# Prompt attention in 20 larger items, with the compressed branch of all heads in one pass

**Profiler page.** One profiled execution on the slowest core, in us unless ns is written; L12 is line 12 of the kernel. 1 busy time (PEld: TensorE's weight loads), 2 busy tenths in 40 slices (PEclk: granted clock), 3 DMA queues, 4 the chain that ended last, 5 costly groups with the idle time before them and its releaser, 6 DMA issues. The chain is left out here.

```text
span 2729.2 us, 44531 instructions
## 1 busy us (share of the span) xinstructions
PE 2652.5 (97%) x17721; PEld 2553.6 (94%) x17721; DVE 1579.2 (58%) x1787; ACT 396.4 (15%) x961; POOL 613.6 (22%) x474
## 2 busy tenths in 40 slices
PE   8999999999999999999997999799999999999997
PEld 7999999899999979999985788799999999999996
DVE  4556555455655675766436566755555565565566
ACT  2000000111000033221114453311000000000002
POOL 1320330133023302542122001333023103302331
PEclk9999999999999999999986999999999999999998
DMA  7566555455655535466544312355565455455542
GB/s 205 151 152 174 144 144 154 128 154 153 170 153 142 143 87 147 131 158 184 146 124 115 101 47 77 94 153 144 139 164 154 130 162 154 134 155 158 145 136 81
DMA packets 736197, 381.07 MB, mean 140 GB/s; under 512 B 66338, under 2 KB 730786, under 8 KB 735858
## 3 DMA queue, kind: packets, MB, share of 16 engines
q1 hardware_dynamic: 717328, 372.29, 49.8%
q10 hardware_dynamic: 18786, 7.67, 1.4%
HBM read 370.60 MB, written 13.38 MB: 141 GB/s over the span
## 5 line engine op out<-in xcount | busy, mean ns | idle before, releaser
L340 PE MATMUL bank<-xh_before,wh_before 128*128 128x320 f32 x1408 | 436.7, 310 | 2.1 <-ACT proj L599 2.1
L341 PE MATMUL bank<-xl_before,wh_before 128*128 128x320 f32 x1408 | 435.9, 310 | 0.0
L342 PE MATMUL bank<-xh_before,wl_before 128*128 128x320 f32 x1408 | 435.8, 310 | 0.0
L340 PE MATMUL bank<-xh_after,wh_after 128*128 128x320 f32 x1376 | 426.0, 310 | 3.3 <-DVE wl_after L377 3.3
L341 PE MATMUL bank<-xl_after,wh_after 128*128 128x320 f32 x1376 | 425.9, 310 | 0.0
L342 PE MATMUL bank<-xh_after,wl_after 128*128 128x320 f32 x1376 | 425.8, 309 | 0.0
L631 POOL TENSOR_TENSOR proj<-proj 128x320 f32<-128x320 f32 x88 | 126.3, 1435 | 1293.8 <-ACT proj L601 1293.8
L375 DVE CAST wh_before<-raw 128x2048 fp32r<-128x2048 f32 (+1 forms) x152 | 164.5, 1083 | 312.6 <-PE bank L342 309.1
L377 DVE TENSOR_TENSOR wl_after<-raw,wh_after 128x2048 fp32r<-128x2048 f32 (+1 forms) x152 | 337.8, 2222 | 5.6 <-ACT wh_after L608 0.4
L377 DVE TENSOR_TENSOR wl_before<-raw,wh_before 128x2048 fp32r<-128x2048 f32 (+1 forms) x152 | 337.7, 2222 | 5.2
L375 DVE CAST wh_after<-raw 128x2048 fp32r<-128x2048 f32 (+1 forms) x151 | 163.9, 1086 | 283.6 <-PE bank L342 282.3
(11 more groups left out here) (281 smaller groups left out, 4731.7 us busy)
## 6 DMA issues: line engine op xcount, KB each, us to landing
raw<-in_w_ffn_in SPq DMA_DIRECT2D x176, 1024.0 KB, 5.7
raw<-in_w_ffn_out SPq DMA_DIRECT2D x128, 704.0 KB, 4.7
half_raw<-in_w_in SPq DMA_DIRECT2D x72, 512.0 KB, 3.9
half_raw<-in_w_in SPq DMA_DIRECT2D x32, 256.0 KB, 3.7
out_raw<-in_w_out SPq DMA_DIRECT2D x16, 512.0 KB, 4.0
out_raw<-in_w_out SPq DMA_DIRECT2D x64, 128.0 KB, 3.0
proj<-in_cache_cmp_kv ACTq DMA_DIRECT2D x64, 64.0 KB, 4.4
state<-in_state_gla SPq DMA_DIRECT2D x4, 1024.0 KB, 6.0
```

The lines of the kernel that those rows point to most:

```text
L340: pe.matmul(out, L.wh[a][:, w], hi[:, k], start=(k == 0), stop=False)
L341: pe.matmul(out, L.wh[a][:, w], lo[:, k], start=False, stop=False)
L342: last = pe.matmul(out, L.wl[a][:, w], hi[:, k], start=False, stop=(k == nk - 1))
```

**Starting point.**

| what | value |
|---|---|
| time, median of 3 runs | 2727.85 us (2726.91 to 2732.07) |
| span of the profiled execution | 2729.2 us |
| TensorE busy | 2652.5 us (97%) |
| VectorE busy | 1579.2 us (58%) |
| ScalarE busy | 396.4 us (15%) |
| GpSimd busy | 613.6 us (22%) |
| first attention matmul of the prompt | 1431.0 us |
| first unit of the output projection | 1471.2 us |
| last first-half unit done, second half starts | 1673.4 us |
| TensorE busy from 1430 to 1470 us | 3.29 + 3.96 + 7.12 + 8.23 of 40 us, at a granted clock of 0.77, 0.50, 0.50, 0.50 |

**Reference program.**

```python
q = rope(heads(nq, NSA_HEADS), qpos).reshape(B, T, NSA_KV, NSA_GROUP, NSA_HD)
...
k_cmp = compress(cmp_all[:, :, 0], cmp_pos[0], cmp_w1[0], cmp_w2[0])
v_cmp = compress(cmp_all[:, :, 1], cmp_pos[1], cmp_w1[1], cmp_w2[1])
o_c, p_c = cmp_attention(q, k_cmp, v_cmp, qpos)
...
o_s = sel_attention(q, qpos, idx, ok, slc_all[:, :, 0], slc_all[:, :, 1], n_sel)
...
o_w = window_attention(q, qpos, win_all[:, :, 0], win_all[:, :, 1], win_pos)
g = jax.nn.sigmoid(ng.reshape(B, T, NSA_KV, NSA_GROUP, 3).astype(f32))
o_n = g[..., 0:1] * o_c + g[..., 1:2] * o_s + g[..., 2:3] * o_w
mix = jnp.concatenate([o_g.reshape(B, T, GLA_WIDTH), o_n.reshape(B, T, NSA_WIDTH)], axis=-1)
return mix @ w_out, ...
```

**Patch.** The 32 prompt items become 12. A first-tile item holds two query groups of two key/value heads (four heads, eight pieces of 128 keys), a second-tile item one group of two heads (four pieces of 256 keys). The matmuls of the two heads alternate between the two halves of the rows, and write to two banks; value products alternate between the two halves of the output partitions and take both groups of a first-tile item at once. The mask is added in place in PSUM, only on the last 128 keys of a piece, and the exponential reads PSUM. The weights are applied by one multiplication over all pieces. The compressed branch of the prompt is scored for all 16 heads ahead of the items, its softmax is made in one pass, it is turned by four transposes, and it enters each item's output by one matmul per group against a block of values. Sequence items keep their compressed branch. The lag falls from three items to two, and turning, units and key turning are placed anew. Past value buffers fall from five to four, and unused helpers and semaphores are removed.

```diff
--- before.py
+++ after.py
-    LAG = 3
+    LAG = 2
...
-    PR = [at(f"probs{i}", M_X0 + 2176 * i, [P, 2, GW]) for i in range(RING)]
-    S = [at(f"scores{i}", M_X0 + 2176 * (RING + i), [P, 2, GW]) for i in range(2)]
...
-    items = [(p, a, g, qt) for qt in range(2) for p in range(2) for g in range(G) for a in range(2)]
-
-    FIRST, EVERY = 10, 3
-    for b in range(NB):
-        items.insert(FIRST + EVERY * b, None)
-    seq = {FIRST + EVERY * b: b for b in range(NB)}
...
+    first = [(p, (g, g + 1), 0) for p in range(2) for g in (0, 2)]
+    second = [(p, (g,), 1) for p in range(2) for g in range(G)]
+    items = first[0:3] + [0, first[3], 1]
+    for b in range(2, NB):
+        items += [second[b - 2], b]
+    items += second[6:8]
...
-    UNIT_AT = {5 + 2 * n: n for n in range(KD)}
-    SPLIT_AT = {2: 0, 3: 1, 4: 2, NI + LAG: KD + 1}
-    SPLIT_AT.update({at - 2: n for at, n in UNIT_AT.items() if n >= 3})
-    SPLIT_AT[NI + LAG - 1] = KD
-    AT_GLA = 2
...
+    unit_step = [s for s in range(2, NI + LAG) if s not in (8, 12, 16, 18)]
+    assert len(unit_step) == KD
+    UNIT_AT = {s: n for n, s in enumerate(unit_step)}
+    SPLIT_AT = {max(s - 2, 0) if n != 1 else 1: n for n, s in enumerate(unit_step)}
+    SPLIT_AT[NI + LAG - 2], SPLIT_AT[NI + LAG - 1] = KD, KD + 1
+    assert sorted(SPLIT_AT.values()) == list(range(KD + 2))
+    V_AT = {0: (0, 1), 1: (2, 3)}
+    unit_bank = lambda j: 7 if j < KD or j % 2 else 0
+    KEYS_AT = {at_item[b] - 2: b for b in range(NB)}
+
...
             def scores(i):
 
                 if i >= 2:
-                    pe.wait_ge(masked, 2 * (i - 1))
-                main, small = bank[i % 2], bank[2]
-                if i == 0:
-                    pe.wait_ge(k_done, 1)
+                    pe.wait_ge(exped, i - 1)
+                elif i == 0:
+                    pe.wait_ge(own_done, 2)
+                else:
+                    pe.wait_ge(c_masked, 4)
+                b0 = i % 2 * 2
                 if i not in seq:
-                    p, a, g, qt = items[i]
-                    w = width(i)
-                    r = slice(a * HD, (a + 1) * HD)
-                    qT = proj[r, T_NQ + 4 * p + g, qt * P:(qt + 1) * P]
+                    p, gs, qt = items[i]
+                    w = piece(i)
                     for n in range(2):
-                        pe.matmul(main[:, n * w:(n + 1) * w], qT, proj[r, T_KV + 4 + 4 * n + p, 0:w],
-                                  start=True, stop=True)
-                    if i:
-                        pe.wait_ge(masked, 2 * i)
-                    pe.matmul(small[:, 32:48], qT, k_cmp[r, NB, p], start=True, stop=True).then_inc(scored, 1)
+                        for j, g in enumerate(gs):
+                            for a in range(2):
+                                r = slice(a * HD, (a + 1) * HD)
+                                c = (n * len(gs) + j) * w
+                                mm = pe.matmul(bank[b0 + a][:, c:c + w], proj[r, T_NQ + 4 * p + g, qt * P:(qt + 1) * P],
+                                               proj[r, T_KV + 4 + 4 * n + p, 0:w], start=True, stop=True)
+                    mm.then_inc(scored, 1)
                     return
...
+                if x == "cmp":
+                    pe.wait_ge(c_weighed, 1)
+                    pe.wait_ge(o_done, 2)
+                    for n in range(4):
+                        mm = pe.transpose(bank[4][0:NCH, n * P:(n + 1) * P],
+                                          C[:, n * 2 * G:(n + 1) * 2 * G].rearrange("p h n -> p (h n)"), ident)
+                    mm.then_inc(turned, 1)
...
+                    p, gs, qt = items[i]
+                    for j, g in enumerate(gs):
+                        pe.matmul(o_bank[:, j * P:(j + 1) * P], v_block[0:NCH, p, g], CT[0:NCH, qt * 2 + p],
+                                  start=(j == 0), stop=False, skip_group_check=True)
                     for n in range(2):
-                        for c in range(chunks):
-                            at = (3 + 2 * n) * 256 + kv * HD
-                            pe.matmul(o, L.kv_tok[:, c, at:at + HD], pt[:, chunks * n + c],
-                                      start=(n == 0 and c == 0), stop=False)
-                    pe.matmul(o, v_small[64:80, NB, kv * HD:(kv + 1) * HD], pt[64:80, 4],
-                              start=False, stop=True).then_inc(out_ready, 1)
+                        for c in range(qt + 1):
+                            for a in range(2):
+                                o = o_bank[a * HD:(a + 1) * HD, 0:len(gs) * P]
+                                at = (3 + 2 * n) * 256 + (2 * p + a) * HD
+                                k = 4 * a + 2 * n + c
+                                mm = pe.matmul(o, L.kv_tok[:, c, at:at + HD],
+                                               pt[:, k:k + len(gs)].rearrange("p j q -> p (j q)"),
+                                               start=False, stop=(n == 1 and c == qt), skip_group_check=True)
+                    mm.then_inc(out_ready, 1)
...
+            pe.wait_ge(k_done, 1)
+            for qt in range(2):
+                for p in range(2):
+                    for g in range(G):
+                        for a in range(2):
+                            r, c = slice(a * HD, (a + 1) * HD), ((qt * 2 + p) * G + g) * NC
+                            mm = pe.matmul(bank[2 + a][:, c:c + NC], proj[r, T_NQ + 4 * p + g, qt * P:(qt + 1) * P],
+                                           k_cmp[r, NB, p, 0:NC], start=True, stop=True)
+            mm.then_inc(c_scored, 1)
...
+                    m, edge = pieces(i), main(i)[:, :, piece(i) - P:piece(i)]
+                    dve.tensor_tensor(edge, edge, L.cst[:, K_CAUSAL:K_CAUSAL + P].unsqueeze(1).to_broadcast([P, m, P]),
+                                      ALU.add).then_inc(masked, 2)
+                    dve.wait_ge(masked, 2 * i + 2)
+                    dve.tensor_reduce(st[:, 0, 0:m], main(i), AX.X, ALU.max).then_inc(maxed, 2)
...
+                dve.reciprocal(st[:, 4, 0:m], st[:, 2, 0:m]).then_inc(summed, 1)
+                dve.wait_ge(summed, 3 * k + 1)
+                for a in range(2):
+                    dve.tensor_tensor(st[:, 3, a * m // 2:(a + 1) * m // 2].rearrange("p (n j) -> p n j", n=2),
+                                      st[:, 4, a * m // 2:(a + 1) * m // 2].rearrange("p (n j) -> p n j", n=2),
+                                      gt[:, h + a * G:h + a * G + g, 1:3].rearrange("p j n -> p n j"), ALU.mult
+                                      ).then_inc(summed, 1)
+                dve.wait_ge(summed, 3 * k + 3)
+                dve.tensor_tensor(ring(k), ring(k), st[:, 3, 0:m].unsqueeze(2).to_broadcast([P, m, piece(k)]), ALU.mult
+                                  ).then_inc(weighed, 1)
...
+            def cmp_weights():
+
+
+                top, low, total, share = (c_stat[:, n] for n in range(4))
+                wide = lambda v: v.unsqueeze(2).to_broadcast([P, 32, NC])
+                dve.wait_ge(c_masked, 4)
+                dve.tensor_reduce(top, C[:], AX.X, ALU.max).then_inc(c_step, 1)
+                dve.wait_ge(c_step, 1)
+                dve.tensor_scalar(low, top, FLOOR, None, ALU.max).then_inc(c_step, 1)
+                dve.wait_ge(c_step, 2)
+                dve.tensor_tensor(C[:], C[:], wide(low), ALU.subtract).then_inc(c_step, 1)
+
+                dve.wait_ge(c_exped, 1)
+                dve.tensor_reduce(total, C[:], AX.X, ALU.add).then_inc(c_step, 1)
+                dve.wait_ge(c_step, 4)
+                dve.tensor_scalar(share, total, 0.5, None, ALU.max).then_inc(c_step, 1)
+                dve.wait_ge(c_step, 5)
+                dve.reciprocal(top, share).then_inc(c_step, 1)
+                dve.wait_ge(c_step, 6)
+                dve.tensor_tensor(low.rearrange("p (t h) -> p t h", t=2), top.rearrange("p (t h) -> p t h", t=2),
+                                  L.gate_tok[:, 0:2].rearrange("p t (h r) -> p t h r", r=3)[:, :, :, 0], ALU.mult
+                                  ).then_inc(c_step, 1)
+                dve.wait_ge(c_step, 7)
+                dve.tensor_tensor(C[:], C[:], wide(low), ALU.mult).then_inc(c_weighed, 1)
...
+                for n in range(pieces(i)):
+                    last = act.activation(ring(i)[:, n], main(i)[:, n], ACT.Exp, scale=sl, bias=st[:, 1, n:n + 1],
+                                          accum_out=st[:, 2, n:n + 1])
+                last.then_inc(exped, 1)
```

More of the change, by code:

```diff
@@ L176, in build @@
         L.sem, L.at = sem, at
-        L.bank = [ctx.enter_context(nc.psum_tensor(f"bank{i}", [P, 512], F32)) for i in range(8)]
+        L.banks = ctx.enter_context(nc.psum_tensor("banks", [P, 8, 512], F32))
+        L.bank = [L.banks[:, i] for i in range(8)]
         L.cst = at("cst", M_CST, [P, K_ALL])
@@ L196, in build @@
         L.taken = [sem(f"taken{a}") for a in range(2)]
-        L.added = [sem(f"added{a}") for a in range(2)]
         L.hidden_made = sem("hidden_made")
```

(219 more changed lines are left out.)

315 lines of the change are left out of this document (118 added, 197 removed).

**Forecast.** The prediction took TensorE to bound the kernel where the change acts. Gains of 15 us (compressed pass), 15 us (overlap) and 2 us (waits) took 32 us off 2728, giving 2696 us, range 2675 to 2718.

**After the run.** The kernel now needs 2.4% less time.

The kernel takes 2662.4 us after the change (median of 4 runs, 2661.33 to 2665.63) against 2729.96 us before (2726.91 to 2732.32): 68 us less by the medians. The ratio of all the runs compared is 0.9762, 95% interval 0.9750 to 0.9773, which makes it 2.4% or 65 us, give or take 3 us. The predicted range ended at 2675 us. The profiled execution after has a span of 2659.2 us (before 2729.2).

A forecast was written before the change was run, and what follows sets the result against it.

The forecast's parts named there:

- its sum: Whole kernel: 15 us from the compressed pass, 15 from overlap, 2 from waits, 32 us off 2728.
- the start stays as long: Start, 1430 to 1470 us: about as long, with compressed softmax and eight gating products still ahead of the first projection unit.
- TensorE bounds the attention: Between 1480 and 1673 us: TensorE busy 186.14 of 193 us, so time follows removed matmuls if VectorE and ScalarE keep up.
- One pass instead of a compressed branch in each item: 32 prompt items: 28.5 us of compressed branch on TensorE replaced by about 13 us of matmuls and transposes, net gain 15 us.
- Scores and value products gain 15 us: Prompt items: alternating halves save 12 and 14 us at full overlap, nothing without; a bit over half taken, 15 us.
- Turning was taken as unchanged: Turning of probabilities in the prompt items: no gain counted for it in the sum.
- The units were taken as unchanged too: Units of the output projection: no gain counted for them in the sum.
- waits give back 2 us: TensorE's waits for turned keys: may give back 2 us.
- The feared other side: 20 coarse TensorE steps: 2 us lost in each and clock falling to half cost over 40 us, about 2738 us; slower 0.07.
- three terms of 15, 15 and 2 us: Attention: net gain of the compressed pass, overlap of scores and value products, and fewer waits for turned keys.

**Why the prediction was wrong.**

The main cause of the measured outcome is that TensorE, which set the pace of the attention, had about 50 us less to work through. Priced at the full clock, the prompt's items fell from 16 x 2.39 + 16 x 3.53 = 95 us to 4 x 3.4 + 8 x 3.2 = 39 us, and 9 us of compressed scoring, values and turning were added ahead of them, 47 us less. With the items that ran at the half clock, scores, values, compressed branch and turning together fell from 109 to 58 us (table). It got there by three means: compressed columns gathered over the heads (about 18 us), two heads' matmuls running at the same time on the two halves of the array (16 to 20 us), and larger batches (13 us by the table, of which an estimated 3 us are the clock: three value batches and three turnings of the first items ran at the half clock before, and cost 2.6 us more than their likes later). The first was shown by leaving the branch out of both kernels, which saved 30 and 12 us. The second was shown by putting both heads' scores and value products on one half, which took 2678.5 us against 2662.4. The third is read from the timelines alone; no run changed the batch size by itself.

The step of the prediction that failed is its sum. It gave scores and values 15 us for the overlap alone, where they gained 28 us, 8 of them in larger batches without any overlap; it put turning (5 us) and the units (5 us) at nothing; and it held that the start stays as long, where it became 4.5 us shorter (41.4 us before, 36.9 after) as TensorE's waits in it shrank.

The table gives TensorE's time from the first attention matmul (at 1429.8 us before, 1425.3 us after; the first is one for compressed values) to the first unit of the second half, from one start to the next in the timelines, each entry good to about 0.2 us. The middle column is the kernel after with both heads' scores and value products on one half:

| us | before | one half | after |
|---|---|---|---|
| prompt scores | 25.9 | 25.1 | 13.9 |
| prompt value products | 27.4 | 20.2 | 11.5 |
| prompt's compressed branch | 32.0 | 14.2 | 13.8 |
| turning of probabilities | 23.8 | 18.8 | 18.9 |
| 16 units of the output projection | 62.5 | 57.4 | 57.5 |
| sequence items' scores, values, key turning | 37.7 | 38.1 | 36.6 |
| compressed values of the sequences, start | 9.8 | 9.0 | 9.0 |
| idle | 24.3 | 15.8 | 18.7 |
| sum | 243.6 | 198.6 | 179.7 |

Point by point, with what the prediction said first:

- TensorE bounds the attention, and the time follows the matmuls taken out: right. TensorE stayed 96% busy in the items, and 64 us of the profiles' 70 us lie in the table's stretch.
- One pass instead of a compressed branch in each item gains 15 us net: right in mechanism, a little small. The branch left out of the kernel before gave 30 us, left out of the kernel after 12 us, so 18 us. The pass cost what was said, 13.8 us against 13; the branch in the items had cost 32.0 us and not 28.5, in part because the first items ran at the half clock.
- Scores and value products gain 15 us, a bit over half of full overlap (26 us): the mechanism was right, the term was too small. They fell by 28 us. The overlap is worth 16 us by the runs with one half and 19 to 20 us by the table, nearly all that there was to gain: with one half they took 45.3 us, with two 25.4. That full overlap came to less than 26 us is because second-tile values had cost 1.02 us and not 1.2, because the larger batches had made the matmuls cheaper first, and because a batch on two halves takes a little more than half the time (1.06 us of 1.92). What larger batches save without any overlap, 7 us on the value products and 1 us on the scores, was left out of the sum.
- Turning was taken as unchanged, since the number of 128x128 turns is the same. It fell by 5 us: two in a row cost 0.36 us before, four 0.59 us, eight 0.80 to 1.09 us after, by what followed them.
- The units were taken as unchanged too. They fell by 5 us with the same matmuls. The clock explains 3.8 us of it: before, the granted clock was 0.50 from 1440 to 1470 us, and the first unit took 6.05 us against 3.55 us after; the sixth took 4.88 us, as the clock was 0.50 again from 1524.2 to 1527.6 us. After, the clock was 1.00 from the first unit on. The rest is some 0.1 us in each of the other units, whose cause stays open.
- The start stays as long, waits give back 2 us: the first half of this failed. TensorE's idle time ahead of the first unit fell from 17.4 to 13.0 us. In the items it fell by 1.1 us, from 6.9 to 5.8, about what was said. The waits of TensorE before and after in this stretch:

```profile
PE bank L1857 <- DVE v_small L1963: 10.7, 3, 7.4
PE bank L1746 <- DVE scores_cmp L1919: 6.7, 1, 6.7
PE bank L1787 <- ACT past_keys_turned L2059: 5.6, 6, 1.5
```

```profile
PE banks L1772 <- DVE scores_cmp L2028: 6.0, 1, 6.0
PE banks L1817 <- ACT probs_turned L2154: 4.7, 4, 1.2
PE banks L1875 <- DVE proj L667: 4.0, 1, 4.0
```

- The feared other side, coarse steps in which TensorE waits for the chain of mask, exponential and weights: it did not come. Four short waits for turned probabilities (4.7 us) and one of 1.1 us ahead of a unit stand in the items; the six for turned keys (5.6 us) are gone from there. The granted clock stayed at 1.00.

So three terms of 15, 15 and 2 us measured about 18, 28 (overlap 20, batches 8) and 6, and turning (5), the units (5) and 2 us of smaller entries were missing: 64 us. Six more us lie outside the stretch. The same work stands ahead of the attention, yet it began at 1429.8 us before and at 1425.3 us after, and between 1423.4 and 1430.2 us in the other profiles. That part lies within the scatter between executions, and no run here ties it to the change. The shorter start does not come from the pass: with the compressed branch left out of both kernels it took 37.3 us before and 30.4 after. What else in the start shortened it was not tried.

**What to carry to other kernels.**

Where TensorE sets the pace with small matmuls, price them from one start to the next and count how many of a kind stand in a row as well as the matmuls: here a turn of 128x128 cost 0.18 us in pairs and 0.10 to 0.14 us in eights. A branch with 16 columns costs nearly as much as one of 128 when it is turned and multiplied by itself in each item, so gather it over all heads. Matmuls of 64 rows or 64 columns should be put on both halves in the same batch and should alternate between them; with eight records of one half ahead of eight of the other, a batch took about 0.5 us longer.

**What the runs showed of the hardware that was not expected.**

- Matmuls on the two halves of the rows, or of the output partitions, overlap almost completely when they alternate: 16 value records in 0.92 us on two halves, in 1.7 to 1.8 us on one, and 8 score records in 1.06 us against 1.92.
- They also overlap over a short distance, out of program order. With eight records of one half queued ahead of eight of the other, the other half's first one started beside the fifth, and the batch took 1.64 us, between the 1.09 us alternating and the 1.98 us on one half. With four ahead of four nothing was lost (1.07 us). Matmuls of the next line started ahead of up to three earlier ones on the other half.
- Turning a 128x16 tile cost 0.32 us, as much as turning two of 128x128 (0.36 us). It is written as a plain matmul with the identity, which leaves two records, where a transpose leaves one; the cost goes with the records and their 128 columns, not with the 16 useful ones.
